# A fifth buffer for the recurrent states of the sample sequences, and another order of the last tile's norm

### Which function is being tuned?

```python
D_MODEL, BATCH, SEQ, DEC_BATCH, DEC_SEQ = 2048, 4, 2048, 128, 8

def hgrn2_scan(q, f, v, S0):
    ...
    def step(S, xs):
        qc, kc, gc, vc = xs
        b = jnp.cumsum(gc, axis=2)
        ...
        o = jnp.einsum('nhts,nhsv->nhtv', A, vc) + jnp.einsum('nhtk,nhkv->nhtv', qc * jnp.exp(b), S)
        bC = b[:, :, -1]
        S_new = jnp.exp(bC)[..., None] * S + jnp.einsum('nhsk,nhsv->nhkv', kc * jnp.exp(bC[:, :, None, :] - b), vc)
        return S_new, o
    ...

def mixer_layer(h, ...):
    proj = h @ w_in
    ...
    gt = jax.nn.sigmoid(gate_logits.reshape(N, L, N_BRANCH, D_MODEL) + b_gate)
    merged = gt[:, :, 0] * pA + gt[:, :, 1] * pB + gt[:, :, 2] * pC
    return merged @ w_out, new_tail, S_new.astype(S0.dtype)

def reference(...):
    ...
    ys, ts, ss = mixer_layer(rmsnorm(hs, g_pre[l]), state_conv[l], state_hgrn[l], ...)
    hs = hs + ys
    ...
    y_prompt = rmsnorm(hp, g_final)
    y_sample = rmsnorm(hs, g_final)
```

### What does the change do?

A fifth state buffer is added, states go round five buffers instead of four, and each is loaded four states ahead. The buffer takes the place of `ufp_t`, which moves into the region that the third K/V buffer (`KV2`) later occupies; for that the third K/V load waits until all 16 stores of the convolution's new tails have landed. For the last output tile, each block is multiplied by the final norm's weight before the norm's factor is known; the sum of squares of the first three blocks is taken ahead and goes into the bias of the logarithm; then VectorE scales three blocks and ScalarE one.

```diff
@@ -455,6 +455,7 @@
     S0b = [Region(185 + i, 186 + i).at("S0b%d" % i, (P, 4, P), BF16) for i in range(2)]
     vp = Region(50, 58).at("vp", (P, 8, 512), BF16)
     S0f = [Region(50 + 2 * i, 52 + 2 * i).at("S0f%d" % i, (P, 4, P), F32) for i in range(4)]
+    S0f.append(Region(187, 189).at("S0f4", (P, 4, P), F32))
     rh = [Region(113, 149), Region(149, 185)]
     vN = [rh[i].at("v%d" % i, (P, 9, 512), BF16) for i in range(2)]
     kh = [rh[i].at("kh%d" % i, (P, 9, 512), BF16) for i in range(2)]
@@ -476,7 +477,7 @@
     rv = Region(194.9375, 202.6875)
     ug = [rv.at("ug%d" % i, (P, 416), F32) for i in range(2)]
     us = [rv.at("us%d" % i, (P, 416), F32) for i in range(2)]
-    ufp_t = Region(187, 188).at("ufp_t", (P, 8, TAIL), F32)
+    ufp_t = Region(201.4375, 202.5).at("ufp_t", (P, 8, TAIL), F32)
     rv = Region(149, 185)
     dcb = rv.at("dcb", (P, NG, MP + 32), BF16)
     Wq = [rv.at("Wq%d" % i, (P, NQ, 32, PH), BF16) for i in range(2)]
@@ -559,8 +560,9 @@
     pc_dve, pw_act, pk_dve, pt_pe, pt_dve, pu_pe, pu_act = S("pc_dve"), S("pw_act"), S("pk_dve"), S("pt_pe"), S("pt_dve"), S("pu_pe"), S("pu_act")
     A_pe, m_dve, U_pe, S_act, W_dve, O_pe, R_pe, R_act, N_dve, Z_act = S("A_pe"), S("m_dve"), S("U_pe"), S("S_act"), S("W_dve"), S("O_pe"), S("R_pe"), S("R_act"), S("N_dve"), S("Z_act")
     L_act, L_pool, X_pe, X_dve, X_pool, oe_dve = S("L_act"), S("L_pool"), S("X_pe"), S("X_dve"), S("X_pool"), S("oe_dve")
-    S0f_in = [S("S0f_in%d" % i) for i in range(4)]
-    S0f_out = [S("S0f_out%d" % i) for i in range(4)]
+    S0f_in = [S("S0f_in%d" % i) for i in range(5)]
+    S0f_out = [S("S0f_out%d" % i) for i in range(5)]
+    all_states_out = [(S0f_out[i], 16 * ((2 * NSEQ - i + 4) // 5)) for i in range(5)]
     hgp_out = S("hgp_out")
     gg_act, gu_dve, cv_act, wb_dve, st_pe = S("gg_act"), S("gu_dve"), S("cv_act"), S("wb_dve"), S("st_pe")
     lf_dve, lf_act, ln_dve, ln_act, cs_act, am_dve, cvi_dve = S("lf_dve"), S("lf_act"), S("ln_dve"), S("ln_act"), S("cs_act"), S("am_dve"), S("cvi_dve")
...
@@ -1174,9 +1176,18 @@
                 tl = s[1]
                 g3 = gstat[:, 3 * tl:3 * tl + 3]
                 e.wait_ge(ys_dve, tl + 1)
-                e.activation(out=g3[:, 1:2], in_=g3[:, 0:1], func=AF.Ln, scale=1.0 / D, bias=EPS).then_inc(yn_act, 1)
+                if tl < 8:
+                    e.activation(out=g3[:, 1:2], in_=g3[:, 0:1], func=AF.Ln, scale=1.0 / D, bias=EPS).then_inc(yn_act, 1)
+                else:
+
+                    e.wait_ge(ysq_act, y_no[3, 8] + 1)
+                    e.activation(out=g3[:, 1:2], in_=gstat[:, 95:96], func=AF.Ln, scale=1.0 / D, bias=g3[:, 0:1]).then_inc(yn_act, 1)
                 e.wait_ge(yn_act, 2 * tl + 1)
                 e.activation(out=g3[:, 2:3], in_=g3[:, 1:2], func=AF.Exp, scale=-0.5).then_inc(yn_act, 1)
+                if tl == 8:
+                    e.wait_ge(yn_act, 18)
+                    e.wait_ge(yg_dve, 2)
+                    e.activation(out=xr[8][:, 512:1024], in_=xr[8][:, 512:1024], func=AF.Copy, scale=g3[:, 2:3]).then_inc(yl_act, 1)
             elif kind == "LN":
                 g = s[1]
                 e.wait_ge(ln_dve, 2 * g + 2)
@@ -1207,10 +1218,10 @@
             elif kind == "L":
                 hb, q = s[1], s[2]
                 nq = NSEQ * hb + q
-                e.wait_ge(S0f_in[q % 4], 16 * (4 * hb + q // 4 + 1))
+                e.wait_ge(S0f_in[nq % 5], 16 * (nq // 5 + 1))
                 if nq >= 2:
                     e.wait_ge(X_pe, nq - 1)
-                e.activation(out=S0b[q % 2], in_=S0f[q % 4], func=AF.Copy).then_inc(L_act, 1)
+                e.activation(out=S0b[q % 2], in_=S0f[nq % 5], func=AF.Copy).then_inc(L_act, 1)
             elif kind == "RS":
                 e.wait_ge(X_pe, NSEQ * (s[1] + 1))
                 square(pos, 9 * s[1] + 8)
@@ -1350,7 +1361,7 @@
                 nq = NSEQ * hb + q
                 e.wait_ge(X_pe, nq + 1)
                 e.wait_ge(L_act, nq + 1)
-                e.tensor_tensor(out=S0f[q % 4], in0=pu, in1=S0f[q % 4], op=ALU.add).then_inc(X_dve, 1)
+                e.tensor_tensor(out=S0f[nq % 5], in0=pu, in1=S0f[nq % 5], op=ALU.add).then_inc(X_dve, 1)
             elif kind == "GE":
                 h, b = s[1], s[2]
                 n = 3 * h + b
@@ -1391,8 +1402,8 @@
                 if g >= 3:
                     e.wait_ge(d_pe, d_no[("CV", g - 3)] + 1)
                 elif g == 2:
-                    for s_ in S0f_out:
-                        e.wait_ge(s_, 128)
+                    for s_, k in all_states_out:
+                        e.wait_ge(s_, k)
                 wv = cvc[:, V_W + g * NQ * PH:V_W + (g + 1) * NQ * PH].rearrange("p (q r) -> p q r", r=PH)
                 mk = cvc[:, V_MASK:V_MASK + 32]
                 e.tensor_tensor(out=Wq[g % 3], in0=wv.unsqueeze(2).to_broadcast([P, NQ, 32, PH]), in1=mk.unsqueeze(1).unsqueeze(3).to_broadcast([P, NQ, 32, PH]), op=ALU.mult).then_inc(wb_dve, 1)
@@ -1512,17 +1523,32 @@
                 e.wait_ge(d_pe, d_no[s] + 1)
 
                 e.scalar_tensor_tensor(out=o, in0=dps[bank_of[d_no[s]]], scalar=0.5, in1=o, op0=ALU.mult, op1=ALU.add).then_inc(y_dve, 1)
+                if tl == 8 and cb > 0:
+                    e.wait_ge(ysq_act, y_no[cb - 1, 8] + 1)
+                    if cb == 3:
+
+                        e.tensor_reduce(out=gstat[:, 24:25], in_=gstat[:, 92:95], axis=mybir.AxisListType.X, op=ALU.add).then_inc(yb_dve, 1)
+                        e.wait_ge(yb_dve, 1)
+                        e.tensor_scalar(out=gstat[:, 24:25], in0=gstat[:, 24:25], scalar1=1.0 / D, scalar2=EPS, op0=ALU.mult, op1=ALU.add).then_inc(ys_dve, 1)
+                    e.wait_ge(gfin_in, 16)
+                    q = xr[8][:, (cb - 1) * 512:cb * 512]
+                    e.tensor_tensor(out=q, in0=q, in1=gfin[:, (cb - 1) * 512:cb * 512], op=ALU.mult).then_inc(yg_dve, 1)
             elif kind == "YN":
                 tl = s[1]
                 e.wait_ge(gfin_in, 16)
                 e.wait_ge(ysq_act, y_no[3, tl] + 1)
-                e.tensor_reduce(out=gstat[:, 3 * tl:3 * tl + 1], in_=gstat[:, 60 + 4 * tl:64 + 4 * tl], axis=mybir.AxisListType.X, op=ALU.add).then_inc(ys_dve, 1)
-                e.wait_ge(yn_act, 2 * tl + 2)
-
-                n = D if tl < 8 else 512
-                for c0 in range(0, D, n):
-                    o = xr[tl][:, c0:c0 + n]
-                    e.scalar_tensor_tensor(out=o, in0=o, scalar=gstat[:, 3 * tl + 2:3 * tl + 3], in1=gfin[:, c0:c0 + n], op0=ALU.mult, op1=ALU.mult).then_inc(yn_dve, 1)
+                if tl < 8:
+                    e.tensor_reduce(out=gstat[:, 3 * tl:3 * tl + 1], in_=gstat[:, 60 + 4 * tl:64 + 4 * tl], axis=mybir.AxisListType.X, op=ALU.add).then_inc(ys_dve, 1)
+                    e.wait_ge(yn_act, 2 * tl + 2)
+                    e.scalar_tensor_tensor(out=xr[tl], in0=xr[tl], scalar=gstat[:, 3 * tl + 2:3 * tl + 3], in1=gfin, op0=ALU.mult, op1=ALU.mult).then_inc(yn_dve, 1)
+                else:
+                    q = xr[8][:, 1536:2048]
+                    e.tensor_tensor(out=q, in0=q, in1=gfin[:, 1536:2048], op=ALU.mult).then_inc(yg_dve, 1)
+                    e.wait_ge(yn_act, 18)
+                    e.wait_ge(yg_dve, 4)
+                    for cb in (0, 2, 3):
+                        q = xr[8][:, cb * 512:(cb + 1) * 512]
+                        e.tensor_scalar(out=q, in0=q, scalar1=gstat[:, 26:27], scalar2=None, op0=ALU.mult).then_inc(yn_dve, 1)
             elif kind == "LF":
                 e.wait_ge(st_pe, NG)
                 e.tensor_scalar(out=mu, in0=st1[:, 0:MP + 32], scalar1=1.0 / 1024, scalar2=None, op0=ALU.mult).then_inc(lf_dve, 1)
@@ -1601,11 +1627,13 @@
             elif kind == "KL":
                 n = s[1]
                 if n == 0:
-                    for s_ in S0f_out:
-                        e.wait_ge(s_, 128)
+                    for s_, k in all_states_out:
+                        e.wait_ge(s_, k)
 
                     e.wait_ge(N_dve, 18)
                     e.wait_ge(gu_dve, 48)
+                elif n == 2:
+                    e.wait_ge(conv_out, 16 * 16)
                 if n >= 3:
                     e.wait_ge(kv_pe, n - 2)
                 e.dma_start(out=KV[n % 3], in_=(kc_d if n % 8 < 4 else vc_d)[4 * (n // 8) + n % 4]).then_inc(kv_in[n % 3], 16)
@@ -1621,7 +1649,7 @@
                 nq = NSEQ * hb + q
                 e.wait_ge(X_dve, nq + 1)
                 e.wait_ge(ec_act, 8 * hb + 8)
-                e.tensor_tensor(out=S0f[q % 4], in0=S0f[q % 4], in1=ebs[:, 4 * hb:4 * hb + 4, q:q + 1].to_broadcast([P, 4, P]), op=ALU.mult).then_inc(X_pool, 1)
+                e.tensor_tensor(out=S0f[nq % 5], in0=S0f[nq % 5], in1=ebs[:, 4 * hb:4 * hb + 4, q:q + 1].to_broadcast([P, 4, P]), op=ALU.mult).then_inc(X_pool, 1)
 
 
     def sp_program(e):
@@ -1642,17 +1670,17 @@
         st_d = lambda d, nq: d[nq // NSEQ, nq % NSEQ]
         flat = lambda t: t.rearrange("k h v -> k (h v)")
         e.wait_ge(pu_pe, 8)
-        for nq in range(3):
```

(26 more changed lines are left out.)

### Where does the old version spend its time?

The page is one execution under the profiler, slowest core; times in us unless marked ns, Lnnn a source line. Parts: engine busy times, 40 slices in busy tenths (PEclk is TensorE's granted clock), DMA queues, the critical chain, the costliest instruction groups (busy, mean ns, idle before and its releaser), DMA issues.

```text
span 1611.4 us, 29767 instructions; the slowest of 8 cores (1592.3 to 1611.4 us)
## 1 busy us (share of the span) xinstructions
PE 1550.6 (96%) x10436; PEld 912.4 (57%) x10436; DVE 617.7 (38%) x1072; ACT 561.9 (35%) x1163; POOL 204.5 (13%) x319
## 2 busy tenths in 40 slices
PE   3899999999999989999999999999999999999997
PEld 2555555566555657765555566666666666665443
DVE  2665433664442445545244432222222222222253
ACT  3555655674545345544133311111111111111222
POOL 0001000451441101111110000001010100101000
PEclk9999999999999999999999999999999999999999
DMA  8933531567787967879788343434343343536772
GB/s 213 269 90 55 90 66 32 136 132 146 154 166 164 191 113 133 144 133 178 145 149 141 52 112 61 78 60 75 63 71 68 63 76 60 98 66 130 158 247 93
DMA packets 69244, 188.18 MB, mean 117 GB/s; under 512 B 12368, under 2 KB 22864, under 8 KB 64336
## 3 DMA queue, kind: packets, MB, share of 16 engines
q0 software_dynamic: 39824, 118.51, 44.8%
q1 hardware_dynamic: 29280, 67.79, 13.2%
HBM read 278.86 MB, written 22.54 MB: 187 GB/s over the span
## 4 chain that ended last, share of the span: by engine, by line
PE 83%; DMA 10%; ACT 2%; DVE 2%; issue 2%; SPq 1%; POOL 0%; DVEq 0%; ACTq 0%; POOLq 0%
PE dps L660 79%; DMA hgrn_s<-S0f 4%; DMA wu<-wt 1%; DMA xr<-x 1%; DMA U<-uph 1%; DMA xt<-xprev 1%; DMA xt<-x 1%; ACT xs L964 1%; PE asc L660 0%; PE aav L660 0%; SPq L1664 0%; DMA S0f<-shgrn 0%; PE sav L660 0%; DVE xs L1243 0%; PE ssc L820 0%
## 5 line engine op out<-in xcount | busy, mean ns | idle before, releaser
L660 PE MATMUL dps<-hT,wu 128*128 128x384 bf16 (+2 forms) x5376 | 925.5, 327 | 1.4 <-DVE qT L1300 0.9
L660 PEld LDWEIGHTS dps<-hT,wu 128*128 128x128 bf16 x5376 | 515.7, 98 | 350.2 <-issue 9.8
L1161 ACT ACTIVATE gt<-dps,cols 128x384 f32<-128x384 f32 x144 | 83.7, 581 | 464.4 <-PE dps L660 464.4
L1578 POOL DMA_DIRECT2D wu<-wt x136 | 74.0, 545 | 960.0 <-PE dps L660 833.9
L1505 DVE SCALAR_TENSOR_TENSOR tt<-gt,dps 128x384 f32<-128x384 f32 x96 | 53.3, 555 | 262.6 <-PE dps L660 262.6
L660 PE MATMUL dps<-wu,merged 128*128 128x512 bf16 x576 | 126.3, 383 | 2.0 <-DVE xr L1514 2.0
L660 PEld LDWEIGHTS dps<-wu,merged 128*128 128x128 bf16 x576 | 56.7, 99 | 71.4 <-issue 4.7
L1503 DVE SCALAR_TENSOR_TENSOR acc<-gt,dps 128x384 f32<-128x384 f32 x48 | 26.6, 555 | 145.7 <-PE dps L660 145.7
L660 PE MATMUL dps<-wu,hT 128*128 128x512 bf16 x288 | 68.4, 393 | 4.3 <-DVE hT L1261 2.1
L660 PE MATMUL dps<-ob,wu 128*128 128x384 bf16 x384 | 70.3, 326 | 0.0
L660 PE MATMUL dps<-aconv,wu 128*128 128x384 bf16 x384 | 70.3, 326 | 0.0
(11 more groups left out here) (197 smaller groups left out, 1562.3 us busy)
## 6 DMA issues: line engine op xcount, KB each, us to landing
wu<-wt POOLq DMA_DIRECT2D x136, 512.0 KB, 6.5
wu<-w_proj POOLq DMA_DIRECT2D x48, 256.0 KB, 5.6
xt<-x SPq DMA_DIRECT2D x9, 1024.0 KB, 8.2
xr<-x SPq DMA_DIRECT2D x9, 1024.0 KB, 8.9
xt<-xprev SPq DMA_DIRECT2D x8, 1024.0 KB, 7.1
S0f<-shgrn SPq DMA_DIRECT2D x32, 256.0 KB, 3.2
hgrn_s<-S0f SPq DMA_DIRECT2D x32, 256.0 KB, 3.5
wu<-w_kv POOLq DMA_DIRECT2D x16, 512.0 KB, 8.5
```

The lines of the kernel that those rows point to most:

```text
L660: ins = e.matmul(out=out, lhsT=l, rhs=r, start=(i == 0), stop=(i == n - 1))
L1161: e.activation(out=gt[n % 2], in_=dps[bank_of[d_no[s]]][:, 0:384], func=AF.Tanh, scale=0.5, bias=cols[:, C_BGATE + i * 16 + f:C_BGATE + i ...
L1578: e.dma_start(out=view, in_=src).then_inc(sem, 16)
```

### What were the times without the change?

| | |
|---|---|
| median of 3 runs | 1615.99 us (1605.04 to 1772.73) |
| profiled execution: its time | 1612.99 us |
| profiled execution: span of the slowest core | 1611.4 us |
| spans of the 8 cores | 1592.3 to 1611.4 us |
| busy: PE, DVE, ACT, POOL | 96%, 38%, 35%, 13% |
| chain that ended last, whole span: PE, all DMA, DMA hgrn_s<-S0f | 83%, 10%, 4% |
| the same chain from 395 to 500 us: DMA hgrn_s<-S0f, PE dps, DMA S0f<-shgrn | 62.5%, 14.5%, 3.1% |
| granted clock 400-420, 420-440, 440-460, 460-480, 480-495 us | 1.00, 0.93, 0.99, 0.91, 1.00 |
| state load and state store, median from issue to landing | 3.2 and 3.5 us |
| states in use (add on DVE) | 289.3 to 491.0 us |

### What happened to the run time?

Change in run time: -0.43%.

Over 21 runs each, the kernel after took 1600.37 us in the median and the kernel before 1605.19 us. The ratio is 0.9957 with a 95% interval of 0.9944 to 0.9970: 6.9 us off, 0.43%. It rests on the 18 runs after and the 19 before in which no die ran slow at a lower granted clock, with means of 1600.1 and 1607.0 us; the two medians over all runs stand only 4.8 us apart. By the bound of 2% that is "same", but it is clear of the measurement's noise.

The account below looks back on a forecast made before the run. TensorE, busy for 96% of the span, was taken as the bound; 5 us of gaps, 1 of clock and 1 at the end summed to 7 us (0.4%) off. From a median of 1616, the likeliest was put at 1607 us, range 1595 to 1618.

Parts of the forecast that it names:

- TensorE bounds the kernel, and only its gaps can be won: Whole kernel: TensorE is busy 96% of the span; only its gaps and the end behind its last matmul can be won.
- The stores keep their rate, each load goes out one state earlier: Second half of the states, 400 to 500 us: store order and rate stay; each load leaves one state earlier.
- The lead removes 5 us of the 6.5 us of gaps, and 1 us of clock: Second half of the states: about 5 us of TensorE's 6.5 us of gaps go; perhaps 1 us of clock loss returns.
- The step that failed: Second half of the states: one state of lead is at least a store landing, median 3.5 us; gaps reach 2.2 us.
- The third load of keys and values, which now waits for the convolution's stores and holds GpSimd's queue, costs nothing: Third K/V load, at 563.74 us: holds GpSimd's queue up to about 9 us; may cost or give 1 us, counted nothing.
- The end saves 1 us: Last output tile: fewer scalings on VectorE, no 0.16 us reduction, and a filled 0.70 us wait save about 1 us.
- The strongest rival: Held queue delays weights, TensorE waits 9 us there and again at later loads, state gaps stay: about 1634 us; slower: 0.03.

### Why was the prediction nearly right in size, and where its terms missed?

The main cause of the measured gain, 6.9 us or 0.43% (ratio 0.9957), is that state loads leave one state earlier in the second half of the recurrence, where TensorE had waited for them. With the state part of the change alone the ratio was 0.9959, and that stretch took 95.0 us in the mean of the cores against 100.0 before (96.3 in the full change). The last tile's part alone measured 1.0002 (0.9977 to 1.0026).

- **TensorE bounds the kernel, and only its gaps can be won.** Held. Stages in which TensorE waited for little kept their length: the first half of the states 98.9 us before and after, the 787 us from the end of the convolution to the residual additions unchanged, the start and the residual additions 0.4 us shorter each.
- **The stores keep their rate, each load goes out one state earlier.** Held, and it is also the limit of the change. In both traces SyncE, the engine that issues them, sends off a load and a store and then nothing for 13 us until that store has landed, from 420.02 to 433.00 us before and from 442.49 to 455.19 us after.
- **The lead removes 5 us of the 6.5 us of gaps, and 1 us of clock.** This term was too large: 6 us forecast, 3.7 us measured in the full change. Its microsecond of clock came: the granted clock from 388 to 510 us rose from 0.981 to 0.990 in the mean of the cores, which over 122 us is 1.1 us less lost. The gaps did not: TensorE's waits fell by 2.1 us, not 5. The step that failed is the lead of "at least one store landing, 3.5 us in the median", set against the longest gap of 2.2 us of one core. The gaps do not come from median landings but from the few slow ones (the store issued at 416 to 420 us took 8.8 to 13.8 us on every core before), and a lead of one state does not cover those: TensorE's waits fell from 6.5 to 4.4 us in the mean of the cores, one of 3.8 us was left on the slowest core, and the granted clock beside it was 0.87 over 20 us. With five buffers but loads three states ahead, each waiting for the store before the last, ScalarE waited 3.3 us in all for state loads instead of 22.6 (18.0 in the change), TensorE not at all in this stretch, the clock stayed at 1.00, and the ratio was 0.9917. So what held the loads was the wait for the newest store, and 6.9 of the 10.6 us lost there (96.3 - 89.4) are left in the change.
- **The third load of keys and values, which now waits for the convolution's stores and holds GpSimd's queue, costs nothing.** Held within the noise. With the moved buffer and its wait alone the ratio was 0.9992 (0.9972 to 1.0012), though the load stood 7.92 us on one core and a weight load could go only behind it.
- **The end saves 1 us.** Half right. On the engines it saves more: the last scaling ends 3.7 us after the start of the last residual addition instead of 5.3, with three scalings of 483 ns each and one of 0.72 us beside them on ScalarE, for four of 746 ns. But SyncE then issues the four stores one right behind the other, and the last goes out 4.4 us after that start instead of 5.3, so 0.9 us is left; and from that issue to the end it takes 4.05 us against 3.6, so 0.4 us is left in the mean of the cores. Even that is within the scatter of this stretch, 8.4 to 9.0 us over the six kernels with the old end. The sum stopped at the engines and left out the issuing and the landing.
- **What the forecast did not have.** In the profiled executions 2.0 us came from the stretch between the last `uph` operation and the end of the convolution, where TensorE waits for the convolution's inputs (`uph`) to be moved. That wait was 0.2 to 7.3 us long over the cores of all traces. The stretch was 1.4 us shorter with the state part alone and 2.0 us longer with the same buffers and loads three ahead, so the 2 us cannot be told from scatter. So the forecast 7 us and the measured 6.9 agree partly by luck, because a term that was 2.3 us too large stands against one that was left out; the time, 1600.37 us, is below the 1607 forecast because the three runs first given had a median of 1616 and the longer series one of 1605.19.

The strongest rival, that the held queue makes TensorE wait at several loads and the state gaps stay, fell in its first half (with that queue held and nothing else changed the time ratio was 0.9992) and was partly right in its second: the stores do set the rate, and 4.4 of 6.5 us of state gaps stayed.

The Trainium skill, DMA: Bandwidth & Descriptors, section "Rules for kernel authors", advises to issue a DMA early, compute, and wait on its semaphore late. The traces agree, and show where the advice was not yet followed: the loads were early, but the wait for the store, one state after its issue, was not late; moved one state later, it took the second half from 100.0 to 89.4 us.

### What carries over to other kernels?

In a ring of buffers that one queue both fills and empties, look at which store the next load waits for before adding a buffer: with N buffers and loads N - 1 ahead it is always the newest one, so only one store is ever on its way, whatever N is. A buffer spent on loading N - 2 ahead, behind the store before the last, was worth 10.6 us of a stretch of 100 here, and spent on one more state of lead 3.7 to 5.0; but the lead must be enough everywhere: with four buffers and two states ahead the same stretch took 89.8 us, but one load that landed in 12.4 to 15.1 us cost 8 us in the first half, where three ahead lost nothing. And size such a term by the slow landings, not by the median: the single gaps of TensorE here, with 13 us without an issue ahead of them, were made by the tail of the distribution.

### What did the runs show of the hardware beyond that?

State transfers of 256 KB, all alike, landed in 2.0 to 12.9 us on the slowest core of the kernel before (median 3.3) and in 2.0 to 14.3 us on that of the kernel with five buffers and two stores in flight (median 4.0); in both stretches looked at (420 to 433 us before, 442 to 455 us after) a slow one, of 12.9 and 12.6 us, went beside weight loads of 10.6 to 10.7 us. That the weight loads make them slow was not tested. Around gaps of TensorE of only 2 to 4 us the granted clock of a 20 us stretch fell to 0.87 to 0.96 on the slowest cores of before and after, that is, a part of it ran at the lower of the two levels, 1.2 instead of 2.4 GHz; not every such gap did it (core 2 of the change had gaps of 3.3 and 2.6 us there and kept 1.00). In the two kernels whose TensorE had no gap in this part of the span it stayed at 1.00 on all cores.
